# History half's last state as a weighted sum of its chunk inputs, instead of rotations and scans

**Profiler page.** One profiled execution on the slowest core, in us unless ns is written; L12 is line 12 of the kernel. 1 busy time (PEld: TensorE's weight loads), 2 busy tenths in 40 slices (PEclk: granted clock), 3 DMA queues, 4 the chain that ended last, 5 costly groups with the idle time before them and its releaser, 6 DMA issues. The chain is left out here.

```text
span 1067.8 us, 21629 instructions; the slowest of 8 cores (1059.0 to 1067.8 us)
## 1 busy us (share of the span) xinstructions
PE 930.3 (87%) x8196; PEld 518.2 (49%) x8196; DVE 537.4 (50%) x984; ACT 376.5 (35%) x565; POOL 286.7 (27%) x255
## 2 busy tenths in 40 slices
PE   0588788788888988686859999999999999999996
PEld 0244445435435536444435565445555445655542
DVE  6989885655755855646122232542223363223264
ACT  4656435454464474364132231211122112113120
POOL 3265230250322230411100023431004142012242
PEclk9987687998998998896789999999999999999998
DMA  9945434831803503218559995218855424855021
GB/s 205 238 127 79 100 41 97 143 60 63 196 2 120 145 1 124 86 36 219 107 124 229 240 219 97 79 57 177 181 99 84 83 72 120 171 102 102 15 66 79
DMA packets 47348, 122.39 MB, mean 115 GB/s; under 512 B 8400, under 2 KB 20432, under 8 KB 47248
## 3 DMA queue, kind: packets, MB, share of 16 engines
q0 software_dynamic: 16592, 45.91, 27.8%
q1 hardware_dynamic: 30656, 75.10, 22.5%
HBM read 142.84 MB, written 30.10 MB: 162 GB/s over the span
## 5 line engine op out<-in xcount | busy, mean ns | idle before, releaser
L1855 PE MATMUL BIG<-d_hT,d_wgu 128*128 128x256 bf16 (+1 forms) x1376 | 232.7, 328 | 6.2 <-DVE d_actT L1958 6.2
L1855 PEld LDWEIGHTS BIG<-d_hT,d_wgu 128*128 128x128 bf16 x1376 | 135.4, 98 | 96.5 <-issue 7.1
L1867 PE MATMUL d_down<-d_wdn,d_actT 128*128 128x512 bf16 x792 | 171.4, 379 | 0.0
L1958 DVE TENSOR_TENSOR d_actT<-BIG,d_sgq 128x512 bf16<-128x512 f32 (+1 forms) x88 | 49.0, 558 | 167.8 <-PE BIG L1855 156.2
L1867 PEld LDWEIGHTS d_down<-d_wdn,d_actT 128*128 128x128 bf16 x792 | 77.5, 98 | 92.8
L1855 PE MATMUL ACC<-d_hT,d_wgu 128*128 128x256 bf16 (+1 forms) x688 | 118.0, 325 | 0.5 <-DVE d_actT L1958 0.5
L1886 ACT ACTIVATE d_sgq<-BIG 128x512 bf16<-128x512 f32 (+1 forms) x88 | 43.0, 490 | 169.3 <-PE BIG L1855 160.6
L1983 POOL DMA_DIRECT2D d_wgu<-w_gate_up x62 | 33.0, 533 | 255.0 <-PE BIG L1855 172.3
L541 PE MATMUL ACC<-tT,w_inb 128*128 128x512 bf16 (+1 forms) x288 | 75.8, 423 | 21.0 <-ACT tT L913 7.3
L1855 PEld LDWEIGHTS ACC<-d_hT,d_wgu 128*128 128x128 bf16 x688 | 67.2, 98 | 44.8 <-issue 1.0
L523 PE MATMUL TP<-identb,xb 128*128 128x128 bf16 x416 | 37.7, 248 | 45.5 <-ACT xb L884 29.9
(11 more groups left out here) (204 smaller groups left out, 1345.3 us busy)
## 6 DMA issues: line engine op xcount, KB each, us to landing
d_wgu<-w_gate_up POOLq DMA_DIRECT2D x66, 512.0 KB, 9.0
z_sc<-xr SPq DMA_DIRECT2D x18, 512.0 KB, 4.8
d_r1q<-z_sc SPq DMA_DIRECT2D x18, 512.0 KB, 16.4
xt<-xprev SPq DMA_DIRECT2D x16, 512.0 KB, 17.1
xt<-xmain SPq DMA_DIRECT2D x16, 512.0 KB, 6.6
xr<-xmain SPq DMA_DIRECT2D x16, 512.0 KB, 12.2
y_main<-d_yo SPq DMA_DIRECT2D x16, 512.0 KB, 2.6
wdn_bf<-w_down POOLq DMA_DIRECT2D x11, 512.0 KB, 11.6
```

The costliest lines, as they stand in the source:

```text
L1855: ins = pe.matmul(gu_bank(u, g)[:, 0:cn], lhsT=wgu[b][:, kt, g * 128:(g + 1) * 128], rhs=hT[p % 2][:, kt, c0:c0 + cn], start=kt == 0, stop ...
L1867: ins = pe.matmul(dnb[h][:], lhsT=actT[:, j, n * 128:(n + 1) * 128], rhs=wdn[:, j, h * 512:(h + 1) * 512], start=j == 0, stop=j == NJ - 1)
L1958: dv.tensor_tensor(out=actT[:, j, c0:c0 + cn], in0=gu_bank(u, 1)[:, 0:cn], in1=sgq[u % 2][:, 0:cn], op=ALU.mult).then_inc(am, 1)
```

**Timings so far.**

| what | before |
|---|---|
| measured times, three runs | 1067.68, 1069.02, 1069.04 us; median 1069.02 us |
| profiled execution, span of the slowest core (5) | 1067.8 us |
| spans of the eight cores | 1059.0 to 1067.8 us |
| busy over the whole span: PE, PEld, DVE, ACT, POOL | 87%, 49%, 50%, 35%, 27% |
| PE busy in 75 to 100, 100 to 125, 125 to 150, 150 to 175 us | 23.0, 19.0, 20.3, 24.2 of 25 us |
| DVE busy in the same stretches | 24.0, 22.2, 20.4, 15.2 of 25 us |
| granted TensorE clock in the same stretches, as a share of full | 0.70, 0.70, 0.70, 0.77 |

**Computes.**

```python
dt = jnp.exp(log_step.astype(f32))[:, None]
mag = jnp.exp(lr * dt)
ab_re, ab_im = mag * jnp.cos(li * dt), mag * jnp.sin(li * dt)
...
bu_re = jnp.einsum('blgc,gpc->blgp', ug, bb_re)
bu_im = jnp.einsum('blgc,gpc->blgp', ug, bb_im)
...
def combine(e1, e2):
    a1r, a1i, b1r, b1i = e1
    a2r, a2i, b2r, b2i = e2
    return (a2r * a1r - a2i * a1i, a2r * a1i + a2i * a1r,
            a2r * b1r - a2i * b1i + b2r, a2r * b1i + a2i * b1r + b2i)

_, _, hr, hi = lax.associative_scan(combine, (a_re, a_im, bu_re, bu_im), axis=1)
```

**Modification.** The last state of a strip is a sum over its 64 chunks, each times a^(8 * steps to the end). `T3` holds these powers as sin, cos and -sin parts (by GpSimd, from an added exponential `magS` and the cosine and sine tables), VectorE takes four products a round and one reduction for both parts, and `history_end` joins the four strips' sums by `p512`, the power for 512 positions. The rounds are now eight: all four strips (256 columns) and two of the four row tiles to a matmul group, into two of BIG's four banks in turn. Beside it: all rounds come after strip 3's projection, with strip 4's projection cut in single groups between them; the table transposes go between the projection groups of strip 2; Xb is made by GpSimd, not VectorE (`expand_b`, and `expand_bm` with a second operation); the normalization of strip 2 goes from GpSimd to ScalarE; the gain scalings of ScalarE, the loads of x, and those of w_outb are issued at other places.

```diff
@@ -46,8 +46,8 @@
 TP_SEQ = []
 TP_SEQ += [("x", _s, g) for _s in range(2) for g in range(4)]
-TP_SEQ += [("cache",)] + [("wst", g) for g in range(8)]
-TP_SEQ += [("x", _s, g) for _s in range(2, 6) for g in range(4)]
+TP_SEQ += [("cache",)] + [("x", 2, g) for g in range(4)] + [("wst", g) for g in range(8)]
+TP_SEQ += [("x", _s, g) for _s in range(3, 6) for g in range(4)]
 TP_SEQ += [("att", 4, m) for m in range(4)]
 for _s in range(5, NSTRIP):
     if _s > 5:
@@ -269,8 +269,13 @@
                 return early.enter_context(nc.sbuf_tensor("a_" + name, list(shape), dt))
             uprev = tb("uprev", [128, 4, NMAIN], BF16)
-            ang = tb("ang", [128, 16, NK], F32)
-            anga = tb("anga", [128, 16, NK], F32)
+
+            with ExitStack() as angles_only:
+                ang = angles_only.enter_context(nc.sbuf_tensor("a_ang", [128, 16, NK], F32))
+                anga = angles_only.enter_context(nc.sbuf_tensor("a_anga", [128, 16, NK], F32))
+            T3 = tb("T3", [128, 16, 3, NC], F32)
+            Rh = tb("Rh", [128, 2, 16 * NPREV], F32)
+            p512 = tb("p512", [128, 2, 16], F32)
             Bqr, Bqi, Cqr, Cqi, Bbr, Bbi, u0, u1 = [tb("q%d" % i, [128, 16, 16], F32) for i in range(8)]
             ckb = tb("ckb", [128, 4, 128], BF16)
             emask = tb("emask", [128, 4], F32)
@@ -283,6 +288,8 @@
             w4 = tb("w4", [128, 16, 9, 16], F32)
             WBr = tb("WBr", [128, 16, 9, 16], F32)
             WBi = tb("WBi", [128, 16, 9, 16], F32)
+            with ExitStack() as mags_only:
+                magS = mags_only.enter_context(nc.sbuf_tensor("a_magS", [128, 16, NC + 1], F32))
             Xb = tb("Xb", [128, 4, 8, 2, 4, 2, 16], BF16)
         xr = [sb("xr%d" % i, [128, D], F32) for i in range(4)]
...
@@ -461,7 +470,7 @@
                 for sq in range(4):
                     sp.dma_start(out=dr["kwin_s"][sq, 0:64, :], in_=dr["ck"][sq, 64:128, :]).then_inc(w_o, 16)
                     sp.dma_start(out=dr["vwin_s"][sq, 0:64, :], in_=dr["cv"][sq, 64:128, :]).then_inc(w_o, 16)
-                for t in range(8, 24):
+                for t in range(16, 24):
                     load_x(t)
                 for s in range(NPREV, NSTRIP):
                     if s > NPREV + 1:
...
@@ -578,8 +587,8 @@
                         ins = pe.transpose(out=bank[:, sq * 128:(sq + 1) * 128], in_=ckb[:, sq, :], identity=identb[:])
                     ins.then_inc(tp_mm, 1)
-                def state_tables():
-                    for g in range(8):
+                def state_tables(groups):
+                    for g in groups:
                         ct, k0 = g // 2, 4 * (g % 2)
                         pe.wait_ge(d_xb, ct + 1)
                         bank = take_tp(("wst", g))
...
@@ -625,34 +634,30 @@
                         if ct == 3:
                             ins.then_inc(s_mm, 1)
-                def states_pair(k, parts=(0, 1)):
-
-                    P, half = k // 2, k % 2
-                    if parts[0] == 0:
-                        if k == 0:
-                            pe.wait_ge(tp_ev, TP_AT[("wst", 7)] + 1)
+                def history(h):
+
+                    ct, pair = h // 2, h % 2
+                    if h == 0:
+                        pe.wait_ge(tp_ev, TP_AT[("wst", 7)] + 1)
                         for n in range(4):
-                            wait_acc_free(pe, ("proj", 2 * P + 1, n))
-                        if k > 0:
-                            pe.wait_ge(s_fr, k)
-                    for i in parts:
-                        ct = 2 * half + i
-                        uc = chunks(uprev[:, ct, P * 1024:(P + 1) * 1024])
-                        for comp in range(2):
-                            col = (i * 2 + comp) * 2 * NC
-                            for r in range(T):
-                                for jj in range(4):
-                                    ins = pe.matmul(BIG[:, jj, col:col + 2 * NC],
-                                                    lhsT=Wst[jj * 32:(jj + 1) * 32, ct, T - 1 - r, comp, :],
-                                                    rhs=uc[jj * 32:(jj + 1) * 32, :, r], start=r == 0, stop=r == T - 1,
-                                                    tile_position=(jj * 32, 0), skip_group_check=True)
-                        if i == 1:
-                            ins.then_inc(s_mm, 1)
+                            wait_acc_free(pe, ("proj", NPREV - 1, n))
+                    if h >= 2:
+                        pe.wait_ge(hh_fr, h - 1)
+                    uc = chunks(uprev[:, ct, :])
+                    for comp in range(2):
+                        col = comp * NPREV * NC
+                        for r in range(T):
+                            for jj in (2 * pair, 2 * pair + 1):
+                                ins = pe.matmul(BIG[:, jj, col:col + NPREV * NC],
+                                                lhsT=Wst[jj * 32:(jj + 1) * 32, ct, T - 1 - r, comp, :],
+                                                rhs=uc[jj * 32:(jj + 1) * 32, :, r], start=r == 0, stop=r == T - 1,
+                                                tile_position=(jj * 32, 0), skip_group_check=True)
+                    ins.then_inc(hh_mm, 1)
                 def scores(s, m, b):
                     P = row0(s) + m
                     if m == 0:
-                        pe.wait_ge(s_fr, s + 1 if s == NPREV else s)
+                        pe.wait_ge(s_fr, max(1, s - NPREV))
                         if b == 0:
                             for n in range(4, 10):
                                 wait_acc_free(pe, ("proj", s, n))
...
@@ -824,16 +821,25 @@
                     transposes("x", s)
                     proj(s, range(4))
                 cache_tr()
-                state_tables()
-                pair_turning(0, 2)
-                proj(2, range(4))
-                pair_turning(1, 3)
+                transposes("x", 2)
+                for n in range(4):
+                    proj(2, (n,))
+                    state_tables((2 * n, 2 * n + 1))
+                transposes("x", 3)
                 proj(3, range(6))
-                pair_turning(2, 4)
-                proj(4, range(4))
+                transposes("x", 4, (0, 1))
+                history(0)
+                transposes("x", 4, (2,))
+                history(1)
+                transposes("x", 4, (3,))
+                for n in range(4):
+                    proj(4, (n,))
+                    history(2 + n)
                 conv_tables()
-                states_pair(3)
-                proj(4, range(4, 10))
+                history(6)
+                proj(4, (4, 5))
+                history(7)
+                proj(4, range(6, 10))
                 states_turning(4, 5)
                 attention(NPREV)
                 ssm_out(NPREV)
@@ -929,10 +935,12 @@
                             act.wait_ge(kv_o, (0, 32, 96)[key[1]])
                         act.copy(out=kvo[:], in_=acc_bank(key)[:, 0:256]).then_inc(acc_act, 1)
-                def ev_state_tables():
+                def ev_cache():
                     bank = begin_tp(("cache",))
                     act.copy(out=kc[:].rearrange("p a b -> p (a b)"), in_=bank[:, 0:512]).then_inc(tp_ev, 1)
-                    for g in range(8):
+
+                def ev_state_tables(groups):
+                    for g in groups:
                         ct, k0 = g // 2, 4 * (g % 2)
                         bank = begin_tp(("wst", g))
                         act.copy(out=Wst[:, ct, k0:k0 + 4].rearrange("p a b c -> p (a b c)"),
@@ -1027,6 +1035,8 @@
                 act.activation(out=dtt[:], in_=dtt[:], func=AF.Exp).then_inc(a_dt, 1)
                 act.wait_ge(d_mag, 1)
                 act.activation(out=mag[:], in_=mag[:], func=AF.Exp).then_inc(a_mag, 1)
+                act.wait_ge(d_mag, 2)
+                act.activation(out=magS[:], in_=magS[:], func=AF.Exp).then_inc(a_mag, 1)
                 act.wait_ge(d_ang, 1)
                 act.wait_ge(ms, 1)
                 act.activation(out=anga[:], in_=ang[:], func=AF.Abs).then_inc(a_trig, 1)
@@ -1046,12 +1056,14 @@
                         if s == NPREV - 1 and n == 5:
                             act.wait_ge(ms, 2)
                         ev_proj(s, n)
-                    if s == 0:
-                        act.wait_ge(p_g, 32)
-                        act.mul(out=b0f, in_=b0f, mul=ALPHA).then_inc(a_b0, 1)
-                        act.mul(out=G0a[:], in_=G0a[:], mul=ALPHA).then_inc(a_b0, 1)
+                        if s == 2:
+                            ev_state_tables((2 * n, 2 * n + 1))
                     if s == 1:
-                        ev_state_tables()
+                        ev_cache()
+                        ln0(2)
+                act.wait_ge(p_g, 32)
+                act.mul(out=b0f, in_=b0f, mul=ALPHA).then_inc(a_b0, 1)
+                act.mul(out=G0a[:], in_=G0a[:], mul=ALPHA).then_inc(a_b0, 1)
                 ev_tT("x", 4)
                 expand_c(1)
```

(196 more changed lines are left out.)

**Estimate beforehand.** TensorE was taken to set the pace between 60 and 175 us; history's matmuls +29, strip 4's projection +4 and saved waits -4 took 1069 to 1098 us, range 1076 to 1112, slower 0.86.

**Effect.** Run time went up by 7.5%.

| | before | after |
|---|---|---|
| median, four runs each | 1068.35 us | 1151.08 us |
| ratio of the runs, 95% interval | | 1.0753 [1.0728, 1.0779] |
| span of the profiled execution, slowest core | 1067.8 us (core 5) | 1150.1 us (core 3) |
| spans of the eight cores | 1059.0 to 1067.8 us | 1140.4 to 1150.1 us |
| busy: PE, DVE, POOL | 930.3, 537.4, 286.7 us | 973.3, 526.3, 300.3 us |

What follows compares the result with a forecast made beforehand.

Steps and rivals of the forecast that it cites:

- The work off VectorE: Rotations and scans taken off VectorE by the change: about 20 us, claimed to lie off the path.
- The pace of the tiles: History's matmuls: pace belongs to each tile's stepped reading; two tiles, 256 columns, 466 ns a group, 60 us in all: +29.
- The rival that it weighed, one limit shared by four tiles: History's matmuls: the same 65,536 columns still take 30 us, only saved waits count, end at 1066 us; faster given 0.09.
- the one reason that it gave for its choice: A 64-column matmul on all 128 rows alone (L717) has mean 294 ns, like 289 ns of one of four tiles.
- The projection at the lower clock: Strip 4's projection, in groups of eight between history's matmuls, may run at the lower clock, 8 in 3.56 us: +4.
- The table transposes' wait and small waits go: -4: The table transposes' wait for ScalarE (1.9 us) and another 2 us of small waits were to go: -4.
- The way to the slow side: GpSimd's expansion of Xb's sixteen pieces of 512, if not sped up by the second operation, makes TensorE wait: 1140 us or more.

**Why the prediction was wrong.**

**The main cause.** The change lost 82.7 us (ratio 1.0753 [1.0728, 1.0779]) for two reasons of about equal size, and neither is the weighted sum. First, the new shape of the history's matmuls, two of the four 32-row tiles at once: they take 59.1 instead of 30.4 us on TensorE, which sets the pace there. Second, work that was moved in the in-order streams ahead of GpSimd's normalized rows (xb): TensorE stood 17.0 and 15.3 us at the transposes of strips 4 and 5 waiting for them, where it had stood 2.3 us. With the order of GpSimd's instructions and of VectorE's statistics mended alone, the kernel took 1118.0 us instead of 1151.1, and with four tiles again on top of it the ratio to before fell from 1.0447 to 1.0208, 26 us.

**Where the 73.6 us until strip 5 went.** Strip 5's transposes began at 236.1 instead of 162.5 us. From the two traces: matmuls +28.7; waits for xb 32.3 - 2.3 = +30.0; strips 2 and 3 +9.2 (strip 3's last projection ends at 106.9 us with no history round done; before, it ended at 112.9 us with 15.2 us of them done, so 97.7 us without them); the rest, +5.7, is mostly strip 4's projection at the lower clock (+4.0). A further 9 us was lost behind that point, which no run isolates; the spans of cores of one execution differ by as much.

**The work off VectorE: off the path, as said.** The prediction let about 20 us of rotations and scans go from VectorE and held that they lie off the path. VectorE's busy time fell by 11.1 us net over the whole span (537.4 to 526.3), and in the rounds VectorE waited 57.2 us for TensorE, so nothing hung on it.

**The pace of the tiles: right.** The prediction held that each tile reads its stepped operand at its own pace, so that two tiles at once double the time: it forecast 60 us, and 59.1 were measured. The rival that it weighed, one limit shared by four tiles, would have left them at 30 us (it put the kernel at 1066 us there, where its own 1069 less 4 makes 1065). But the one reason that it gave for its choice was worth nothing, and that the choice came out right was luck: it took the equal mean durations of two forms as evidence, yet the history's 128-column matmuls show 399 ns in kernels where they took 30.4, 36.5 and 51.0 us in sum. These durations are modelled; the distances between starts are measured. The kernel before, with only the issue order changed so that two tiles stay in flight for 32 matmuls, took 51.0 us for them instead of 30.4. With the operand of the changed kernel read without a step they took 24.5 us and the kernel 1110.3 us, in one execution. The Trainium skill, SBUF — State Buffer, section Door 1: The DMA port swizzle, says that SBUF has lines of 16 bytes and that each access that goes on to a new line pays; with one element in every 16 bytes, the trace agrees (1.76 ns a column, 451 ns for 256, against 0.83 at the lower clock without the step). The Trainium skill, in the same section, counts a reach of 8 bf16 elements as free of this cost; at a step of exactly 8 the measured pace says otherwise, and the measurement decides. The Trainium skill, TensorE: Matmul & The Clock Gate, section Measured speedup vs the span model, has 3.07 times for four 32-row tiles of 512 columns over one; here four against two gave 59.1 / 30.4 = 1.94 times, so the stepped read agrees with tiles that run side by side.

**The projection at the lower clock: right.** The forecast was +4 us for cutting strip 4's projection into groups of eight matmuls between the rounds; the four groups took 13.35 instead of 9.35 us. The granted clock was 0.50 to 0.59 in the four groups, and 0.75 in the uncut projection of the kernel before.

**"The table transposes' wait and small waits go: -4": the step that failed.** This term was to cover all of the rearranging, and had the wrong sign and size. The prediction took from the waits of before (1.9 us for ScalarE at the table transposes, and 2 us of small ones) what could be saved, and didn't ask what each moved instruction would stand behind, nor what would stand behind it. The scaling of b0f (the bias rows' source) had moved in ScalarE's stream behind strip 3's evictions, and GpSimd's bias rows wait for it ahead of strip 4's xb. The load of w_outb, which stands ahead of strip 5's xb, and VectorE's statistics, which that xb needs, had both moved behind the history's last state. All three moves were in the diff. They cost 30.0 us, and the mended order gave 33 us back by the medians; how the second wait divides between the load and the statistics no run shows, but GpSimd's wait for the statistics ended only 3.5 us before that xb began, so the load put back alone could have saved no more.

**Strips 2 and 3: missed, +9.2 us.** Before, the history's rounds stood between the transposes of strips 2 and 3, while ScalarE evicted them, and the table transposes stood where strip 2's xb was made. In the kernel after, TensorE waits 5.5 us for ScalarE's xb of strip 2, and both strips' transposes run one after another at ScalarE's eviction pace. With both main causes mended, the kernel stayed about 22 us over before; strip 5 began 12.8 us late there, and this is most of it. That it comes from these places was read from the trace and not tried.

**The way to the slow side: near in number, wrong in cause.** The prediction named 1140 us or more, should GpSimd be slow in making Xb, from 3.5 us for 256 elements. GpSimd took 0.68 us for each piece of 512, the table transposes waited 0.3 us for it, and the loss came from where GpSimd stood waiting. The same added operation left the 256-element form at 3.4 us, so that is not what made the other one fast.

**What to carry to other kernels.**

When a diff moves an instruction in an in-order engine's stream, walk that stream: for each wait, write down when it ends and what critical output stands behind it; 33 us here hung on where a few calls stand. Matmuls of few rows with a stepped operand are paid by the tile and the column at the reading's pace, so keep all four row tiles in flight, issued step by step, or pack the operand first (what the packing itself costs was not measured here). Compute such costs from distances between starts, never from the durations of overlapping matmuls.

**What the runs showed of the hardware that was not expected.**

- TensorE kept its pace with a stepped operand at either clock: a round of 32 matmuls took 7.38 to 7.41 us at granted clocks of 0.50 to 0.87, and in the kernel before 64 took 3.80 us at 0.82 and 3.79 us at 0.50, while the round without the step took 3.6 us at 0.50 and 1.92 us at 1.00.
- Matmuls for idle row tiles began about four steps (eight matmuls) before their turn: changing tiles every 16 matmuls took 36.5 us in sum, every 32 matmuls 51.0 us, where starts in strict order, one step saved at a change, would give near 54 and 57 us (an estimate from the 226 ns of a step). The Trainium skill, TensorE: Matmul & The Clock Gate, section The mechanism, has matmuls start strictly in program order. The two sums differ from that here, and the measurement decides; which instructions start early can't be read from the records, which don't name the tile.
- VectorE and GpSimd held each other up while both multiplied two f32 tensors: VectorE's product of 2048 elements took 4.46 us beside GpSimd's of 1024 in 4.49 us, where VectorE had taken 2.29 us in the kernel before and GpSimd 2.36 us for 1024 elements. It looks like turns, not like a shared pace: VectorE's first product, begun 0.02 us before GpSimd's, took its usual 2.28 us, GpSimd's ended 2.2 us after that, and VectorE's second 2.2 us after GpSimd's. The rows are VectorE's and then GpSimd's of the kernel after:

```profile
39.51 2.28 DVE L1146 TENSOR_TENSOR a_WBr<-a_q,a_Pr 128x2048 f32<-128x2048 f32 x1
41.71 4.46 DVE L1146 TENSOR_TENSOR a_w<-a_q,a_Pi 128x2048 f32<-128x2048 f32 x1
```

```profile
39.53 4.49 POOL L1663 TENSOR_TENSOR a_T<-a_magS,cosT 128x1024 f32<-128x1024 f32 x1
```
